# Two heads' attention scores multiplied in turn, each on its own half of the array's rows

**Profiler page.** The page is one execution under the profiler, slowest core; times in us unless marked ns, Lnnn a source line. Parts: engine busy times, 40 slices in busy tenths (PEclk is TensorE's granted clock), DMA queues, the critical chain, the costliest instruction groups (busy, mean ns, idle before and its releaser), DMA issues.

```text
span 788.7 us, 11152 instructions; the slowest of 8 cores (776.9 to 788.7 us)
## 1 busy us (share of the span) xinstructions
PE 765.0 (97%) x4512; PEld 729.3 (92%) x4512; DVE 443.4 (56%) x758; ACT 298.6 (38%) x444; POOL 117.9 (15%) x92
## 2 busy tenths in 40 slices
PE   4999999999999999999999999999999999899997
PEld 4899999999999999999999999988999878688886
DVE  4765363534346363534536352498964559787772
ACT  5742312221131222113122211476434648876660
POOL 1310000010000101000010102666742000000000
PEclk9999999999999999999999999998999999988888
DMA  8436131122113112211311220325442107999960
GB/s 229 139 84 184 54 107 54 54 71 90 54 54 108 54 54 81 78 56 54 107 54 54 87 74 1 108 54 144 130 127 73 54 0 232 302 306 336 321 235 27
DMA packets 26418, 88.52 MB, mean 112 GB/s; under 512 B 2944, under 2 KB 5248, under 8 KB 26368
## 3 DMA queue, kind: packets, MB, share of 16 engines
q1 hardware_dynamic: 26224, 87.46, 36.0%
q10 hardware_dynamic: 144, 0.36, 0.2%
HBM read 87.28 MB, written 0.52 MB: 111 GB/s over the span
## 4 chain that ended last, share of the span: by engine, by line
PE 88%; DVE 6%; ACT 3%; DMA 1%; SPq 1%; issue 1%; POOL 0%; DVEq 0%; ACTq 0%; POOLq 0%
PE ps L1117 29%; PE ps L1119 28%; PE ps L1118 28%; DVE xl L798 2%; DMA h<-in_xT 1%; DVE acc L397 1%; PE ps L1272 1%; DVE wl L786 1%; DVE xl L786 1%; DVE h L845 1%; PE ps L1361 1%; ACT wh L488 0%; ACT xh L497 0%; PE ps L1281 0%; PE ps L1445 0%
## 5 line engine op out<-in xcount | busy, mean ns | idle before, releaser
L1117 PE MATMUL ps<-xh,wh 128*128 128x352 f32 (+1 forms) x832 | 268.8, 323 | 10.5 <-DVE xl L798 10.3
L1118 PE MATMUL ps<-xl,wh 128*128 128x352 f32 (+1 forms) x832 | 267.4, 321 | 0.0
L1119 PE MATMUL ps<-xh,wl 128*128 128x352 f32 (+1 forms) x832 | 267.2, 321 | 0.0
L1117 PEld LDWEIGHTS ps<-xh,wh 128*128 128x128 f32 x832 | 157.8, 190 | 10.8 <-issue 10.3
L488 ACT ACTIVATE wh<-wraw 128x1024 fp32r<-128x1024 f32 x110 | 111.3, 1047 | 123.4 <-PE ps L1119 115.2
L1118 PEld LDWEIGHTS ps<-xl,wh 128*128 128x128 f32 x832 | 157.9, 190 | 0.0
L1119 PEld LDWEIGHTS ps<-xh,wl 128*128 128x128 f32 x832 | 157.8, 190 | 0.0
L1117 PE MATMUL ps<-kh,wh 128*128 128x352 f32 x352 | 114.0, 324 | 0.1
L1118 PE MATMUL ps<-kl,wh 128*128 128x352 f32 x352 | 113.2, 322 | 0.0
L1119 PE MATMUL ps<-kh,wl 128*128 128x352 f32 x352 | 113.2, 322 | 0.0
L786 DVE TENSOR_TENSOR wl<-wraw,wh 128x1024 fp32r<-128x1024 f32 x86 | 102.3, 1220 | 11.9 <-ACT wh L488 11.9
(11 more groups left out here) (197 smaller groups left out, 878.8 us busy)
## 6 DMA issues: line engine op xcount, KB each, us to landing
wraw<-in_stream SPq DMA_DIRECT2D x120, 512.0 KB, 4.5
h<-in_stream SPq DMA_DIRECT2D x31, 512.0 KB, 10.1
tmp<-in_stream SPq DMA_DIRECT2D x7, 512.0 KB, 9.7
h<-in_xT SPq DMA_DIRECT2D x8, 352.0 KB, 9.5
wraw<-in_stream SPq DMA_DIRECT2D x4, 256.0 KB, 6.2
out<-hq SPq DMA_DIRECT2D x2, 256.0 KB, 2.1
along<-in_table ACTq DMA_DIRECT2D x1, 352.0 KB, 3.2
consts<-in_smalls SPq DMA_DIRECT2D x1, 81.0 KB, 2.1
```

Source lines behind the costliest of these rows:

```text
L1117: nc.tensor.matmul(o, lhs_hi, rhs_hi, start=start, stop=False)
L1118: nc.tensor.matmul(o, lhs_hi, rhs_lo, start=False, stop=False)
L1119: return nc.tensor.matmul(o, lhs_lo, rhs_hi, start=False, stop=stop)
```

**Timings so far.**

- time, median of 3 runs: 783.57 us (783.1 to 783.64)
- span of the profiled execution, slowest core: 788.7 us
- spans of the 8 cores in it: 776.9 to 788.7 us
- PE (TensorE matmul) busy: 765.0 us, 97%
- PEld (TensorE weight load) busy: 729.3 us, 92%
- DVE (VectorE) busy: 443.4 us, 56%
- ACT (ScalarE) busy: 298.6 us, 38%
- chain that ended last, by engine: PE 88%, DVE 6%, ACT 3%

**Reference program.**

```python
h = h + 0.5 * _swiglu(_rms(h, ffn1_norm[l]), ffn1_w_gate[l], ffn1_w_up[l], ffn1_w_down[l])
u = _rms(h, mix_norm[l]) @ w_in[l]
q, k, v, ca, cg = jnp.split(u, np.cumsum([D_ATTN, D_ATTN, D_ATTN, D_CONV]).tolist(), axis=-1)
q = _rms(q.reshape(B, S, ATTN_HEADS, HEAD_DIM), q_norm[l])
k = _rms(k.reshape(B, S, ATTN_HEADS, HEAD_DIM), k_norm[l])
...
for window, dilation in DILATED_PATTERNS:
    o, lse = _dilated_causal_attn(q, k, v, window, dilation)
...
h = h + jnp.concatenate([attn, conv], axis=-1) @ w_out[l]
h = h + 0.5 * _swiglu(_rms(h, ffn2_norm[l]), ffn2_w_gate[l], ffn2_w_up[l], ffn2_w_down[l])
```

**Modification.**

`score(n)`, which multiplied one head's 512 columns in three products and then its 192 columns in three, becomes `scores(p)`, which takes both heads of a pair: for each width, and for each of the three products, first the even head and then the odd one. The waits of the two heads stand together ahead of the pair, and each head's signal is on its last product.

```diff
-            def score(n):
-                p, rows = n // 2, slice(DH * (n % 2), DH * (n % 2) + DH)
+            def scores(p):
+
                 pe.wait_ge(qs["lo"], 1)
                 pe.wait_ge(ks["lo"], p + 1)
-                if n == 0:
+                if p == 0:
                     pe.wait_ge(ks["raw"], 8)
-                elif n == 1:
                     pe.wait_ge(v_lo, 2)
                 else:
-                    pe.wait_ge(s_masked, n - 1)
+                    pe.wait_ge(s_masked, 2 * p)
                 for c in range(0, KEYS, 512):
                     w = min(512, KEYS - c)
-                    mm = three(ps[:, score_bank(n) + c // 512, 0:w], qh[rows, p, :], ql[rows, p, :], kh[rows, p, c:c + w], kl[rows, p, c:c + w],
-                               True, True)
-                mm.then_inc(s_done, 1)
+                    for step, (q, k) in enumerate(((qh, kh), (qh, kl), (ql, kh))):
+                        for e in range(2):
+                            rows = slice(DH * e, DH * e + DH)
+                            mm = nc.tensor.matmul(ps[:, score_bank(e) + c // 512, 0:w], q[rows, p, :], k[rows, p, c:c + w],
+                                                  start=step == 0, stop=step == 2)
+                            if c + w == KEYS and step == 2:
+                                mm.then_inc(s_done, 1)
...
-            score(0)
-            score(1)
-            for n in range(1, 4):
-                v_tile(n + 1)
-                score(2 * n)
-                score(2 * n + 1)
+            scores(0)
+            for p in range(1, PAIRS):
+                v_tile(p + 1)
+                scores(p)
```

**Estimate beforehand.** The prediction took TensorE to bound the kernel in the four score groups. Pairs two to four saving 0.9 to 1.8 us and the first pair gaining nothing summed to about 1.2 us: 782.4 us, range 781.0 to 783.9 us.

**After the run.** About level: a run takes 0.19% less time than it did.

With the change the kernel takes 782.26 us (median of 20 runs), against 783.65 us for the kernel before (20 runs). The ratio is 0.9981, with a 95% interval from 0.9974 to 0.9988: about 1.5 us faster, with an interval from 0.9 to 2.0 us. Some cores ran at a lower granted clock, so three of these 40 runs are left out of the ratio, and the experiments further on are compared by spans (a core's time from its first to its last instruction) of cores at the same granted clock, 0.996 where nothing else is said: medians, within one set of runs.

The account below looks back on a forecast made before the run.

Parts of the forecast that it names:

- the halves overlap already before the change: Second pair before the change: a product of each head starts at 625.45 and 625.46 us, read as overlap at their border.
- The gain of a pair: Score pairs two to four: 1.2 to 1.5 us a pair, saving 0.3 to 0.6 us each, 0.9 to 1.8 us together.
- The first pair gains nothing: First score pair: waits whole for value tile 1's low part, ends between 0.1 us earlier and 0.3 us later.
- What TensorE saves arrives at the end: Four score groups to last value tile: DMA stands still there, so the whole gain passes on to the kernel's end.
- The way to the other side: Score pairs: alternating halves stops overlap, 1.4 us more, first wait adds 0.9 us: 785.9 us; slower by over 0.2%, chance 0.09.

**Why the prediction was right, and which term was too small.**

**The main cause: two products on different row halves run at once, and the order decides how many do.** Three of the four pairs of heads went from 1.78 to 1.21 us in the chain of waits, 0.57 us each, 1.71 us together; measured were 783.65 against 782.26 us, ratio 0.9981 (0.9974 to 0.9988), about 1.5 us. With both heads' products put on the same half of the rows, and nothing else changed, a pair took 2.23 us, and cores at the same granted clock took 1.8 to 2.4 us longer than with the kernel before. With the heads one after the other behind the joined waits, a pair was back at 1.77 us. So the change's joined waits gave nothing.

**That the halves overlap already before the change: right.** The kernel before had a 512-column product of either head starting at 625.45 and 625.46 us. This is why the gain was 0.57 us a pair and not the 1.02 us between 2.23 and 1.21. But the prediction read it as an overlap at the border of the heads, and that step was wrong, though its sum did not rest on it: the 1.78 us came from the chain. The odd head's first product ran beside the even head's third and passed three 192-column products that stood ahead of it in the program. In the kernel before, the source view of that stretch shows it, the odd head's 512-column product at 625.46 us and the even head's 192-column one about 0.2 us later:

```profile
L1117 PE MATMUL ps<-kh,qh x2: 253/373/493, 625.5 to 625.7; 64*128 64x512 f32 x1, 64*128 64x192 f32 x1
```

**The gain of a pair: the mechanism right, the sum too small.** The prediction left open whether a step of 192 columns takes one slot of 0.10 us or two, gave 1.2 to 1.5 us a pair, and summed to about 1.2 us in all. The twins of 192 columns start 0.09 and 0.11 us apart, one slot a step. The pair of 1.21 us is the low end, and this term, forecast at 0.9 to 1.8 us, measured 1.71 us. The chain shows that the sum was too small; the times alone, 1.5 us with an interval from 0.9 to 2.0, can't tell it from 1.2.

**The first pair gains nothing: right.** Both its heads now wait for the low part of value tile 1, because the odd head's scores go to the same bank of PSUM. From the end of the transposes ahead of it to its own end it took 2.25 us before and 2.27 us after, 1.00 us of it idle. With the first pair alone in turn, cores at a granted clock of 0.996 took 778.1 us against 778.0 before. With two steps of the next value tile moved into the wait, the idle time went to zero, the pair took 1.20 us, and the cores took 2.5 us less than before.

**What TensorE saves arrives at the end: right.** The prediction passed the whole gain on. In the score groups, the changed kernel saved 1.71 us and the one with the filled wait 2.76 us; the device time of the first fell by 1.5 us, and the spans of the second by 2.5 us at the same clock. That is the whole saving to within the scatter. The DMA moved nothing in any score group, before or after, and from the last score group to the turning of the probabilities it took 5.70 and 5.71 us.

**The way to the other side: it did not come.** The prediction's rival, by which taking the heads in turn stops the overlap and costs 2.3 us, is refuted. Taking them in turn made the overlap complete, in all six steps of a pair.

The Trainium skill, "TensorE: Matmul & The Clock Gate", section "Why this matters for your kernels", says that products with few contraction rows run concurrently when their operands lie in different row groups. The trace agrees: in the second pair of the changed kernel, the twins on the two 64-row halves start within 0.01 us of each other.

**What to carry to other kernels.**

As this kernel shows, two streams of matmuls that each use half of the array's rows can share it, but only while the other half's next product stands close behind in the program. Here up to three waiting products were passed, and with four or five waiting the second stream began one or two products late; writing them in turn is the safe form, and a pair of heads cost 1.21 us instead of 2.23 in series. Before counting a gain, look how much of it the trace already shows as products that start together, and whether joining two streams makes the first wait for what only the second needed: 1.00 us in this kernel, which other work could fill.

**What the runs showed of the hardware that was not expected.**

Products started out of the order of the program. Where three products of the even head stood ahead of the odd head's first, both heads began together (1.21 us a pair). Where five stood ahead, the odd head began with the even head's second (624.53 and 624.54 us; 1.55 us a pair); where six did, with its third (625.45 and 625.46 us; 1.78 us). In the last two cases exactly three waiting products were passed, and in the first, two. What sets this reach, a count of instructions or of weight loads, stays open. The Trainium skill, "TensorE: Matmul & The Clock Gate", section "The mechanism", says that matmuls start and end strictly in order. The traces differ for products of different row halves, and the measurement decides: the 512-column product that began at 625.46 us stands in the program behind the 192-column one that began about 0.2 us later.
